# Sample tile's mixing and first main tile's attention interleaved with the prefix's RG-LRU; sample FFN merged into the last tile's

## The edit

The prefix and the first main tile become one stage, `front`, of 18 units; a unit is one pair of the four 128-channel blocks of a tile's RG-LRU. Each engine's program for a unit has four places where `side(k)` puts a step of something else: first the sample tile's mixing up to its first LayerNorm, then the first main tile's QKV and attention. The RG-LRU of unit u-1 runs behind the convolution of unit u. The cast of the conv's output to bf16 goes from POOL to ACT; the prefix's PSUM tiles take two banks for the input projection and two for the gates, where they took four and four. The sample tile's h1 goes to DRAM and back, and its FFN uses the weights of the last main tile's FFN, block by block; its last LayerNorm stands at the end. GpSimd's queue loads w_in in four pieces by rows and columns (the LRU's input columns first), the FFN weights' copies are waited for block by block, and the copies of the sample's caches to the outputs move to the first main FFN.

```diff
...
+M0 = NT_PRE
+TEND = NT_PRE + NT_MAIN
+SMP = -1
+NU = 2 * (NT_PRE + 1)
+Q_STATE, Q_XR, Q_XE, Q_CONV, Q_XB, Q_GATE, Q_ACTS, Q_NEG, Q_ROOT, Q_REC, Q_Y = 8, 10, 11, (12, 12, 13, 13), 14, 15, 16, 17, 18, 19, 20
+Q_MIXL, Q_SSQ, Q_CO, Q_LO = 22, 23, 24, 25
+Q_TAIL = 16
+Q_QKV = 22
+Q_KT = 26
+Q_ATT = 28
+Q_DIV = Q_ATT + 11
+Q_RMS, Q_YN, Q_MT, Q_OUT = 42, 43, 44, 46
+Q_LN_ROOT, Q_LN_ADD, Q_HB, Q_HT = 50, 51, 52, 53
+Q_M0 = 41
+Q_M0ATT = 57
+Q_KEEP = 68
...
+        def smp_qk(i):
+            if i:
+                pe.wait_ge(*s_a[i - 1, "EXP"])
+            for b in range(2 * i, min(2 * i + 2, NB + 1)):
+                nk = 128 if b < NB else NS
                 for j in range(2):
+                    kt = kTc[64 * j:64 * j + 64, b * 128:(b + 1) * 128] if b < NB else kT[64 * j:64 * j + 64, 128:128 + NS]
+                    m = pe.matmul(ps[4 + j][0:nk, 256 * (b % 2):256 * (b % 2) + 256].rearrange("p (c q) -> p c q", q=NS), kt,
+                                  qT[64 * j:64 * j + 64, :, 0:NS], start=True, stop=True)
+            m.then_inc(*s_p.tick(i, "QK"))
+        def smp_pv(i):
+            pe.wait_ge(*s_v[i, "MSK"])
+            for b in range(2 * i, min(2 * i + 2, NB + 1)):
+                nk = 128 if b < NB else NS
                 for h in range(8):
                     j, g = h // 4, h % 4
+                    vv = vaugc[:, b, j, :] if b < NB else vaug[0:NS, 1, j, :]
+                    m = pe.matmul(ps[6 + j][0:NS, g * 65:(g + 1) * 65], pT[0:nk, b % 4, h * NS:(h + 1) * NS], vv, start=False,
                                   stop=b == NB and g == 3)
+            m.then_inc(*s_p.tick(i, "PV"))
+        def side(k):
+            T = SMP
...
+            if k == Q_XR:
+                pe.wait_ge(*xt_lane(T)[T])
+                pe.wait_ge(*c_wq.all())
+                pe.wait_ge(*s_v[3, "HC"])
+                for c in range(4):
+                    proj_fm(T, c, c * 128, xr_ps(T, c), "XR")
+                for c in range(4):
+                    proj_fm(T, c, 512 + c * 128, gt_ps(T, c), "GT")
...
+            i = k - Q_ATT
+            if 0 <= i - 2 <= NB // 2:
+                smp_pv(i - 2)
+            if 0 <= i <= NB // 2:
+                smp_qk(i)
+            if k == Q_MT:
+                mix_transposes(T, 0)
+            if k == Q_OUT:
+                out_proj(T)
+            if k == Q_HT:
+                h_transposes(T, 0)
+            for s in range(4):
+                if k == Q_M0 + 4 * s:
+                    if s:
+                        pe.wait_ge(*q_a[M0, s - 1, "KTC"])
+                    else:
+                        pe.wait_ge(*xt_lane(M0)[M0])
+                        for j in range(2):
+                            pe.wait_ge(*a_v[SMP, 0, j, "SCL"])
+                    qkv_proj(M0, s, True)
+                if k == Q_M0 + 4 * s + 2:
+                    qk_transposes(M0, s, True)
+            i = k - Q_M0ATT
+            for it in (2 * i - 4, 2 * i - 3):
+                if 0 <= it < 16:
+                    att_pv(M0, it)
+            for it in (2 * i, 2 * i + 1):
+                if 0 <= it < 16:
+                    att_qk(M0, it)
+        def front():
+            front_xr(0, 0)
+            front_xr(0, 1)
+            for u in range(NU):
+                if u == 1:
+                    pe.wait_ge(*c_gate.all())
+                for h in range(2):
+                    if u:
+                        lru_gates((u - 1) // 2, 2 * ((u - 1) % 2) + h)
+                    side(4 * u + h)
+                for h in range(2):
+                    if u + 1 < NU:
+                        front_xr((u + 1) // 2, 2 * ((u + 1) % 2) + h)
+                if u + 1 == NU:
+                    for c in range(4):
+                        if c < 2:
+                            pe.wait_ge(*l_a[M0, 2 + c, "XE"])
+                        else:
+                            pe.wait_ge(*a_a[M0, 12 + c, "EXP"])
+                        proj_fm(M0, c, 512 + c * 128, gt_ps(M0, c), "GT")
+                side(4 * u + 2)
+                side(4 * u + 3)
+            lru_gates(M0, 2)
+            lru_gates(M0, 3)
+            pe.wait_ge(*a_v[M0, 3, 1, "SCL"])
+            ssq_open(M0)
+            for c in range(4):
+                sum_sq(M0, c)
+            ssq_close(M0)
+            for s in range(4):
+                mix_transposes(M0, s)
...
         def gate_up(T, f):
             sl = f % 3
             bG, bU = ps[(2 * f) % 4], ps[(2 * f + 1) % 4]
+            eG, eU = ps[4 + (2 * f) % 4][:, 0:NS], ps[4 + (2 * f + 1) % 4][:, 0:NS]
+            last = is_last(T)
             if f == 0:
+                for s in range(4):
                     pe.wait_ge(*o_a[T, s, "HTC"])
+                if last:
+                    pe.wait_ge(*d_he["T"])
+                else:
                     pe.wait_ge(*q_a[T + 1, 0, "KTC"])
+            if f == 1 and not last:
                 pe.wait_ge(*l_a[T + 1, 3, "GE"])
             pe.wait_ge(*d_gu[sl][T, f])
             if f >= 2:
                 pe.wait_ge(*f_v[T, f - 2, "SG"])
+                if last:
+                    pe.wait_ge(*f_v[SMP, f - 2, "SG"])
             for k in range(8):
+                m = pe.matmul(bG[:, :], wgu[:, sl, 0, k, :], h1T[:, k, :], start=k == 0, stop=k == 7)
+                if last:
+                    me = pe.matmul(eG, wgu[:, sl, 0, k, :], h1T_e[:, k, :], start=k == 0, stop=k == 7)
             m.then_inc(*f_p.tick(T, f, "G"))
+            if last:
+                me.then_inc(*f_p.tick(SMP, f, "G"))
             if f >= 2:
                 pe.wait_ge(*f_v[T, f - 2, "HD"])
+                if last:
+                    pe.wait_ge(*f_v[SMP, f - 2, "HD"])
+            elif f == 0 and not last:
                 pe.wait_ge(*q_a[T + 1, 1, "KTC"])
             for k in range(8):
+                if last:
+                    me = pe.matmul(eU, wgu[:, sl, 1, k, :], h1T_e[:, k, :], start=k == 0, stop=k == 7)
+                m = pe.matmul(bU[:, :], wgu[:, sl, 1, k, :], h1T[:, k, :], start=k == 0, stop=k == 7)
+            if last:
+                me.then_inc(*f_p.tick(SMP, f, "U"))
             m.then_inc(*f_p.tick(T, f, "U"))
         def down(T, i):
             dh, fp = i // 11, i % 11
             pe.wait_ge(*d_dn[i % 4][T, i])
             if i == 0:
                 pe.wait_ge(*f_v[T, NF - 1, "HD"])
+                if is_last(T):
+                    pe.wait_ge(*f_v[SMP, NF - 1, "HD"])
+            if is_last(T):
+                for f2 in range(2):
+                    f = 2 * fp + f2
+                    m = pe.matmul(ps[4 + dh][0:NS, :], hid_e[:, f, :], wdn[:, i % 4, f2, :], start=f == 0, stop=f == NF - 1)
+                if fp == 10:
+                    m.then_inc(*f_p.tick(SMP, dh, "ACC"))
+            for s in range(4):
                 for f2 in range(2):
                     f = 2 * fp + f2
                     if dh == 1 and f == 0:
                         pe.wait_ge(*f_v[T, 0, s, "DN"])
+                    m = pe.matmul(ps[s][:, :], hidT[:, f, s * 128:(s + 1) * 128], wdn[:, i % 4, f2, :],
                                   start=f == 0, stop=f == NF - 1)
+                    if f == NF - 1 and s < 3:
                         m.then_inc(*f_p.tick(T, dh, s, "ACC"))
             m.then_inc(*f_p.tick(T, i, "D"))
...
+        def front():
+            xr_evac(0, 0)
+            xr_evac(0, 1)
+            for u in range(NU):
+                T, c0 = u // 2, 2 * (u % 2)
+                if u == 1:
+                    ac.wait_ge(*i_v["hb"])
+                for h in range(2):
+                    if u:
+                        gate_acts((u - 1) // 2, 2 * ((u - 1) % 2) + h)
+                    side(4 * u + h)
+                for h in range(2):
+                    xc_cast(T, c0 + h)
+                side(4 * u + 2)
+                for h in range(2):
+                    if u:
+                        in_sqrt((u - 1) // 2, 2 * ((u - 1) % 2) + h)
+                for h in range(2):
+                    if u + 1 < NU:
+                        xr_evac((u + 1) // 2, 2 * ((u + 1) % 2) + h)
+                if u + 1 == NU:
+                    for c in range(4):
+                        gate_evac(M0, c)
+                side(4 * u + 3)
+            for c in (2, 3):
+                gate_acts(M0, c)
+            for c in (0, 1):
+                lru_mix(M0, c)
+            for c in (2, 3):
+                in_sqrt(M0, c)
+            for c in (2, 3):
+                lru_mix(M0, c)
+            rms_sqrt(M0)
+            for s in range(4):
+                mix_copy(M0, s)
...
+        def front():
+            for u in range(NU):
+                T, c0 = u // 2, 2 * (u % 2)
+                for h in range(2):
+                    conv(T, c0 + h)
+                    side(4 * u + h)
+                if u:
+                    lru_first(u - 1)
+                side(4 * u + 2)
+                if u:
+                    lru_second(u - 1)
+                if u == NU - 3:
+                    ve.wait_ge(*c_flag.all())
```

(192 more changed lines are left out.)

873 lines of the change are left out of this document (434 added, 439 removed).

## The computation

```python
xr, gate, q, k, v = jnp.split(x @ w_in + b_in, SPLITS, axis=-1)
lru_out, lru_last = rg_lru(causal_conv(concat(hist, xr)), lru_h0, ...)   # scan over the sequence
y_lru  = gelu(gate) * lru_out
y_attn = swa_banded(rope(q), rope(k), v, sinks)            # sample: swa_with_buffer, with the cache
y_mix  = concat(rms_norm(y_lru), rms_norm(y_attn)) @ w_out + b_out
h1  = layer_norm(ALPHA * x + y_mix)
hid = silu(h1 @ w_gate) * (h1 @ w_up)                      # D_FF = 2816: 22 blocks of 128
h2  = layer_norm(ALPHA * h1 + hid @ w_down)
```

## The kernel as it stood

| | |
|---|---|
| Median of 3 runs | 2007.34 us (2006.13 to 2011.71) |
| Profiled execution | 2001.82 us; its span 2000.2 us on the slowest core (1983.3 to 2000.2 over the cores) |
| PE matmul busy | 1584.9 us (79%) |
| DVE busy | 1352.0 us (68%) |
| ACT busy | 763.8 us (38%) |
| POOL busy | 140.3 us (7%) |
| Chain that ended last | PE 50%, DVE 24%, issue 14%, DMA 5%, ACT 5% |
| GpSimd's DMA queue | 41.67 MB, 16.3% of 16 engines' span |

### Its profile

The page is one execution under the profiler, slowest core; times in us unless marked ns, Lnnn a source line. Parts: engine busy times, 40 slices in busy tenths (PEclk is TensorE's granted clock), DMA queues, the critical chain, the costliest instruction groups (busy, mean ns, idle before and its releaser), DMA issues.

```text
span 2000.2 us, 28025 instructions; the slowest of 8 cores (1983.3 to 2000.2 us)
## 1 busy us (share of the span) xinstructions
PE 1584.9 (79%) x8281; PEld 749.9 (37%) x8430; DVE 1352.0 (68%) x2553; ACT 763.8 (38%) x1270; POOL 140.3 (7%) x121
## 2 busy tenths in 40 slices
PE   0542431666899998899899889988998999897895
PEld 0110111344344454444344434443453444443442
DVE  0688686466577488848865885688488748865544
ACT  0476564244254235315431642244135315431310
POOL 2121112000001000100010010001000200010000
PEclk9876665675899999999999999999999999998898
DMA  9799878025424423451544254335414551542353
GB/s 183 105 120 122 110 98 163 9 84 164 126 89 163 128 49 125 170 156 37 169 148 106 69 188 133 69 99 190 136 46 141 175 130 45 186 129 76 106 163 111
DMA packets 96939, 240.80 MB, mean 120 GB/s; under 512 B 16436, under 2 KB 34740, under 8 KB 96056
## 3 DMA queue, kind: packets, MB, share of 16 engines
q1 hardware_dynamic: 69160, 197.34, 30.9%
q0 software_dynamic: 27632, 41.67, 16.3%
HBM read 263.26 MB, written 36.71 MB: 150 GB/s over the span
## 4 chain that ended last, share of the span: by engine, by line
PE 50%; DVE 24%; issue 14%; DMA 5%; ACT 5%; DVEq 1%; another core or an unknown queue 0%; POOL 0%; ACTq 0%; SPq 0%; POOLq 0%
PE ps L585 15%; PE ps L564 9%; PE ps L571 8%; DVE lt L950 5%; PE ps L603 5%; PE ps L333 4%; DMA w_in_sb<-w_in 2%; DVE lt L996 2%; DVE bnst L1122 2%; DVE hs_sb L950 2%; PE ps L373 2%; DMA xh<-xpreT 2%; DVE hidT L950 2%; DVE xh L950 2%; PE ps L502 2%
## 5 line engine op out<-in xcount | busy, mean ns | idle before, releaser
L564 PE MATMUL ps<-h1T,wgu 128*128 128x512 bf16 (+1 forms) x1544 | 356.0, 374 | 30.2 <-DVE hs_sb L950 21.6
L571 PE MATMUL ps<-h1T,wgu 128*128 128x512 bf16 (+1 forms) x1553 | 348.4, 366 | 1.6
L585 PE MATMUL ps<-wdn,hidT 128*128 128x512 bf16 (+1 forms) x1415 | 326.6, 383 | 12.3 <-DMA wdn<-wdn_b 5.6
L564 PEld LDWEIGHTS ps<-h1T,wgu 128*128 128x128 bf16 x1584 | 146.0, 104 | 204.0 <-issue 72.4
L571 PEld LDWEIGHTS ps<-h1T,wgu 128*128 128x128 bf16 x1584 | 150.0, 102 | 173.7 <-issue 13.4
L585 PEld LDWEIGHTS ps<-wdn,hidT 128*128 128x128 bf16 (+1 forms) x1452 | 137.7, 99 | 174.5 <-issue 25.1
L821 ACT ACTIVATE hs_sb<-ps 128x512 f32<-128x512 f32 (+1 forms) x198 | 108.6, 550 | 189.7 <-PE ps L564 179.2
L950 DVE SCALAR_TENSOR_TENSOR xh<-xh,st,vrow_sb 128x1024 f32<-128x1024 f32 (+1 forms) x132 | 168.7, 1283 | 7.9 <-DVE st L1151 0.9
L950 DVE SCALAR_TENSOR_TENSOR hs_sb<-hs_sb,ps 128x512 f32<-128x512 f32 (+1 forms) x198 | 124.8, 630 | 71.1 <-ACT hs_sb L821 71.0
L333 PE MATMUL ps<-xh,w_in_sb 128*128 128x512 bf16 x250 | 81.3, 486 | 109.7 <-DMA w_in_sb<-w_in 60.2
L950 DVE SCALAR_TENSOR_TENSOR xh<-xh,ps 128x512 f32<-128x512 f32 (+1 forms) x66 | 41.0, 681 | 171.9 <-PE ps L585 171.5
(11 more groups left out here) (189 smaller groups left out, 2081.0 us busy)
## 6 DMA issues: line engine op xcount, KB each, us to landing
wgu<-wgu_b SPq DMA_DIRECT2D x198, 512.0 KB, 3.6
wdn<-wdn_b SPq DMA_DIRECT2D x198, 256.0 KB, 2.9
xh<-xmain SPq DMA_DIRECT2D x32, 512.0 KB, 5.3
yp<-xh SPq DMA_DIRECT2D x32, 512.0 KB, 5.8
wgu_b<-w_gu POOLq DMA_DIRECT2D x6, 1536.0 KB, 31.4
xh<-xpreT POOLq DMA_DIRECT2D x8, 1024.0 KB, 26.3
hidT<-xmainT POOLq DMA_DIRECT2D x8, 1024.0 KB, 11.7
wdn_b<-w_dn POOLq DMA_DIRECT2D x6, 768.0 KB, 36.8
```

Source lines behind the costliest of these rows:

```text
L564: m = pe.matmul(bG[:, 0:ncol], wgu[:, sl, 0, k, :], h1T[:, k, 0:ncol], start=k == 0, stop=k == 7)
L571: m = pe.matmul(bU[:, 0:ncol], wgu[:, sl, 1, k, :], h1T[:, k, 0:ncol], start=k == 0, stop=k == 7)
L585: m = pe.matmul(ps[s][0:nt, :], hidT[:, f, s * nt:(s + 1) * nt], wdn[:, i % 4, f2, :], start=f == 0, stop=f == NF - 1)
```

## Expected

The prediction took DVE and DMA, not TensorE, to set the time up to the first main output projection. Packing gave -134 us and the sample FFN +29, about -105 us: 1900 us, range 1870 to 1940.

## On the chip

New time over old: 0.9567, so faster.

The changed kernel takes 1921.19 us (median; 1918.62 to 1959.78) against 2006.74 us before (2003.98 to 2011.71): a ratio of 0.9567, 95% interval 0.9544 to 0.9591, so 86 us less. Its highest time is a run in which one die was disturbed; the ratio leaves it out.

What follows compares the result with a forecast made beforehand.

Steps and rivals of the forecast that it cites:

- The earlier start, put near 35 us: Start of the front: near 35 us, since only the LRU columns of w_in and one input are needed.
- The 42 us wait for a prefix input, counted as DVE idle: Before the change, DVE idles 42 us for one prefix input that stands behind weight copies in the queue.
- tiles of 29 us: RG-LRU in the front: nine tiles at 29 us of wall each, 261 us, of DVE work that stays.
- The first main output projection at 390 us, 134 us earlier: End of the front: packing the stages starts this projection near 390 us instead of 524 us.
- nine tiles of 26 and 73 for the rest: DVE work in the front: 26 us a tile; sample's mixing about 35 us, first main tile's other work about 38 us.
- The sample FFN on the last tile's weights, +29 us: Last tile, bound by PE: small matmuls 10 to 18 us, wide ones 11 us, last LayerNorm about 5 us; 29 us added.
- the 352 small ones: Sample FFN's 352 small matmuls: about 0.03 to 0.05 us each, 10 to 18 us in all.
- the 44 wide ones: Sample FFN's 44 matmuls of 512 columns: 0.25 us each, 11 us in all.
- The main tiles stay as they are: After the front: the steady main tiles stay as they are, with no term in the sum.
- The slower side: waits that stretch each unit to 26 us: Front: in-order waits stretch each of 18 units to 26 us, front ends past 500 us, time 2015 us; slower 0.02.

## Looking back

### Why the prediction was right

The forecast was 1900 us, with 1870 to 1940 as its range; the kernel takes 1921 us against 2007, and the direction, the mechanism and most of the size hold. Two terms inside the sum were off in opposite ways, and one was put at nothing and was not.

**The main cause.** The 86 us come from side work put into DVE's idle time before the first main output projection. With all else of the change kept, but the sample tile's mixing and the first main tile's attention run one behind the other after the prefix, the kernel took 1989 us: 68 of the 86 us were gone, while DVE's work up to that projection was the same (292 us against 290, from 46 us on, core 1) and the wall time 424 us instead of 358. In its serial part DVE was busy 59 of 106 us and waited for PE's projections and ACT's exponentials. Of the 68 us, 18 came back when the prefix's inputs stood ahead of the weight copies in GpSimd's queue, and 50 did not: these are the waits of one engine for the next, for the serial part took as long with the DMA engines at 0.60 of their time as with them at 0.09 (128 and 127 us). The Trainium skill, page "Perfetto Trace Analysis", section "Optimization Strategy", says that where the most contended engine changes over time, interleaving those regimes may help; this case agrees in kind: DVE was busy 175 of 236 us in the serial kernel's prefix, no engine was full in its side steps, and interleaving the two gave those 68 us.

**The earlier start, put near 35 us.** Right. DVE's first convolution came at 38 us instead of 66. With w_in loaded by rows again it came at 54 us, and the time rose by 17 us, all of the 16 us by which the start was late. The other 12 us were not in the reason given (only the LRU's columns and one input are needed): the two copies of the sample's caches, 1 MB each, no longer run beside the load of w_in, which they did from 21 us on in the kernel before. Smaller loads were moved too, so that the copies are the cause is read from the traces, and not run alone.

**The 42 us wait for a prefix input, counted as DVE idle.** Mis-sized. The chain of waits before has a piece of 42 us on that transfer, but a piece of the chain runs back to when its DMA became the last cause, and DVE still had work then. DVE itself stood for 9.6 us (timeline of DVE before, core 2; idle time in brackets):

```profile
216.33 0.17 DVE L966 COPY hist<-xe_sb 128x3 f32<-128x3 f32 x1 [9.57 <-ACT xe_sb L701]
```

The sum did not subtract the 42 us as such, since it was built from tiles of 29 us upward, so this did little harm.

**The first main output projection at 390 us, 134 us earlier.** It came at 400 to 404 us over the cores; on one core in both profiles it moved from 526 to 404, 122 us. Two errors lie under this, and they partly cancel. The packing was taken as that of a pure prefix, 52 us of DVE in 60 (87%); the whole front reached 296 of 366 us (81%), for even in units with side steps DVE waits for ACT's square roots. On the other side, the sum counted 307 us of DVE work (nine tiles of 26 and 73 for the rest) and DVE had 296. From start to projection the forecast had 355 us and core 1 took 366; the 296 us at 87% would have taken 340. So the packing cost some 25 us more than forecast, and the smaller work, by luck, gave about 15 back. (The sum also used 29 us a tile, where half of 60 is 30.) DVE's longest waits for ACT after, 46 to 400 us:

```profile
DVE wgu L1108 <- ACT wgu L843: 11.9, 5, 4.9
DVE lt L1108 <- ACT lt L843: 10.6, 7, 3.9
```

**The sample FFN on the last tile's weights, +29 us.** It measured +28 us from the last output projection to the end, and each term comes near its forecast. On core 1 the gate and up matmuls took 88 us instead of 78 (+10; 10 to 18 were forecast for the 352 small ones), the down matmuls 53.5 instead of 39.5 (+14; 11 for the 44 wide ones), and what follows 27 instead of 23 (+4; 5 for the LayerNorm). The groups of PE that the merging adds in the last tile:

```profile
L668 PE MATMUL ps<-mixT,wgu 128*128 128x64 bf16 x176 | 34.3, 195 | 0.0
L680 PE MATMUL ps<-mixT,wgu 128*128 128x64 bf16 x176 | 33.9, 193 | 0.0
L696 PE MATMUL ps<-wdn,mixT 128*64 128x512 bf16 x44 | 13.6, 390 | 1.1 <-DVE mixT L1108 1.1
```

Their busy time is not what they cost, since matmuls overlap: the means of 0.19 us and more are far above the 10 us that 352 of them added. What merging the sample FFN gains on the whole is less clear. Its weight stream was not what cost time: in the kernel before, taking away most of the sample FFN's weight loads left the time unchanged (2005.5 us, ratio 0.9992). The kernel with serial side steps took 188 us on core 1 from DVE's last convolution of the prefix to the first main output projection (282 to 470); the kernel before took 230 (296 to 526). These 41 us go to the sample FFN's leaving and to the new order of the steps together, and the last tile gives 28 us back. So merging the FFN and the new order together gain about 13 us. This split is worked out from the runs, and not run alone.

**The main tiles stay as they are.** Wrong for the first: from its output projection to the next it took 191 us instead of 180. PE waits 8.7 us there for the weights of block 9, because the two copies of the sample's caches, moved to block 8, are issued on the same queue just ahead of those loads. With the copies issued some 170 us earlier the wait was gone, the first tile took 176 to 183 us over the cores instead of 187 to 191, and the time was 1914.3 us. The intervals of the two times overlap, so the time alone does not show the gain; the cores' first tiles do.

**The cast of the prefix convolution, not in the sum at all.** On POOL it lengthens DVE instructions beside it (818 against 682 ns, 264 against 169 ns on the mean), about 10 us of DVE work in the front. The Trainium skill, page "SBUF — State Buffer", section "Who interferes with whom", says that a DVE instruction with two SBUF inputs contends with a GpSimd instruction that reads SBUF, and that a copy in a 2-port mode contends with GpSimd; the durations agree (that the short copies ran in such a mode, no row says). Put back on POOL the kernel took 1926.3 us, 5 us more and with overlapping intervals. The front ended as before (402 to 404 us over the cores, against 400 to 404), since DVE works longer and waits less for ACT. What the cast's move is worth over the whole kernel stays open, between 3 us less and 14 us more by the ends of the two intervals.

**The slower side: waits that stretch each unit to 26 us.** Did not come. The 18 units took 20 us each.

So the miss of 21 us is, on core 1, some 14 us in the front (3 of a later start, the rest looser packing less the smaller work) and 11 us in the first main tile, whose cause is the copies' new place; the term at the end was right.

### What to carry to other kernels

Where two stages follow each other, one full on an engine and the other waiting from engine to engine, forecast their interleaving from the busy time of the fullest engine over both, at a packing looser than that of the full stage alone (81% here, where 87% was forecast), and not from what either takes alone. Read a long DMA piece in the chain of waits beside the idle time of the engine that needs the data: 42 us there were 10 us here. When a transfer is moved out of the way, look at what stands behind it in its new queue.

### What the runs showed of the hardware

The stretch of serial side steps took 127 us between the same two DVE steps with the DMA engines at 0.09 of their time and 128 us with them at 0.60: here the traffic of GpSimd's queue did not slow these engines' work. Taking most of the sample FFN's weight loads from the kernel before brought the traffic of that stretch from 165 to 32 GB/s and changed the time by less than 0.3% either way. Casts on POOL lengthened DVE's two-input instructions beside them from 682 to 818 ns on the mean.
